# Memory rows turned by VectorE and transfers, the sixth feed-forward slice turned by VectorE alone, its gate and up products moved ahead of down 4

## The diff under test

`turn_memory` and `turn_last` go. The memory rows are turned as the first five hidden slices are: VectorE transposes squares (`memory_squares`), and sixteen transfers for each half move them (`M_SENT`); ScalarE then applies gain and bias from there one round later. The sixth hidden slice is turned by VectorE alone, with sixteen transposes, each of which reads 32 partitions and writes another group of 32. The four blocks of the sixth slice's gate and up products come before the down blocks of the fourth slice, and the fifth hidden slice has columns 4 to 7 of `h_hi` and `h_lo`, the sixth columns 0 and 1. The split of the memory rows into high and low parts and some small VectorE work move to later places.

```diff
@@ -63,10 +63,10 @@
     if n == 0 and kind != "D":
         return i + (4 if kind == "U" else 0)
     if kind == "D":
-        return 8 + 12 * n + 8 + i if n < 4 else 60 + i
+        return 8 + 12 * n + 8 + i if n < 3 else 56 + i if n == 3 else 60 + i
     if n < 5:
         return 8 + 12 * (n - 1) + (4 if kind == "U" else 0) + i
-    return 56 + i
+    return 52 + i
 
 
...
         hf, _ = region(2 * 512, 2, 512)
         h_quads = [region(ARENA - 8 * S if f < 2 else 16 * S, QUADS, 2, 4 * QUAD)[0] for f in range(4)]
         h_turned = [region(ARENA - 4 * S if f < 2 else 20 * S, QUADS, 2, 4 * QUAD)[0] for f in range(4)]
+        m_quads, m_turned = (region((11 + 4 * k) * S, QUADS, 2, 4 * QUAD)[0] for k in range(2))
+        h_last = [region(ARENA - 4 * S if f < 2 else 20 * S, 2, S)[0] for f in range(4)]
         diag, at = region(4 * 512, 2, P)
 
         p_raw, at = region(at, 2, S)
...
         FFN_AT = (FIRST["ffn1"], FIRST["ffn2"] + 2, FFN3, FFN4)
-        H_SENT = {FFN_AT[f] + ffn_place(*(("D", n - 1) if n else ("G", 1))) + RAW + RING: (f, n) for f in range(4) for n in range(TURNED)}
+        H_NEXT = (("G", 1), ("D", 0), ("D", 1), ("D", 2), ("G", 5))
+        H_SENT = {FFN_AT[f] + ffn_place(*H_NEXT[n]) + RAW + RING: (f, n) for f in range(4) for n in range(TURNED)}
+        M_SENT = {FFN_AT[0] + ffn_place("D", h + 1, 3) + RAW + RING: h for h in range(2)}
         AHEAD_AT = {FIRST["xa_q0"] + 4: (0, FIRST["mem1c"]), FIRST["xa_q1"] + 4: (1, FIRST["mem1e"])}
 
...
-
-            return h[:, 0:4, t * P:(t + 1) * P].rearrange("p c (q s) -> p q c s", s=QUAD)
+        def hidden_to(h, n, t):
+
+            c = H_AT[n]
+            return h[:, c:c + 4, t * P:(t + 1) * P].rearrange("p c (q s) -> p q c s", s=QUAD)
 
...
+                if b in M_SENT:
+                    h = M_SENT[b]
+                    sp.wait_ge(m_turn, 2 * h + 2)
+                    if h:
+                        sp.wait_ge(mem_g, 4)
                     for q in range(QUADS):
                         for r in range(QUADS):
-                            sp.dma_start(h_turned[f][r * QUAD:(r + 1) * QUAD, q, :, :], h_quads[f][q * QUAD:(q + 1) * QUAD, r, :, :]
-                                         ).then_inc(h_in, 16)
+                            sp.dma_start(m_turned[r * QUAD:(r + 1) * QUAD, q, :, :], m_quads[q * QUAD:(q + 1) * QUAD, r, :, :]
+                                         ).then_inc(m_in, 16)
...
             def memory_gain(h):
-                for c in range(4 * h, 4 * h + 4):
-                    act.wait_ge(mem_t, c // 2 + 1)
-                    nc.scalar.activation(mem_f[:, c, :], half(2 + c // 2 % 2, c), ACT.Identity, scale=col("mem_g", c),
+                act.wait_ge(m_in, MOVED * (h + 1))
+                for k in range(4):
+                    c = 4 * h + k
+                    nc.scalar.activation(mem_f[:, c, :].rearrange("p (t q s) -> p q t s", t=2, s=QUAD),
+                                         m_turned[:, :, :, k * QUAD:(k + 1) * QUAD], ACT.Identity, scale=col("mem_g", c),
                                          bias=col("mem_b", c)).then_inc(mem_g, 1)
...
                 def hidden_hi(n):
-                    act.wait_ge(h_in, 16 * QUADS * QUADS * (TURNED * f + n + 1))
-                    if n:
+                    act.wait_ge(h_in, MOVED * (TURNED * f + n + 1))
+                    if 1 <= n < 4:
                         done(b1 + ffn_place("D", n - 1, 3))
                     for t in range(2):
-                        nc.scalar.activation(hidden_to(h_hi, t), hidden_from(f, t), ACT.Copy).then_inc(f_hh, 1)
+                        nc.scalar.activation(hidden_to(h_hi, n, t), hidden_from(f, t), ACT.Copy).then_inc(f_hh, 1)
 
                 def last_hidden_hi():
-                    act.wait_ge(f_t, f + 1)
-                    nc.scalar.activation(flat(h_hi[:, 4:6, :]), PB[2][:, :], ACT.Copy).then_inc(f_hh, 1)
+                    act.wait_ge(h_end, f + 1)
+                    done(b1 + ffn_place("D", 3, 1))
+                    nc.scalar.activation(h_hi[:, 0:2, :], h_last[f], ACT.Copy).then_inc(f_hh, 2)
...
-                        if f == 0 and n == 4 and i == 1:
-                            memory_hi()
                     sig(n)
                     if n == 1:
                         hidden_hi(0)
                     for i in range(4):
                         behind(b1 + ffn_place("U", n, i))
-                    for i in range(4):
-                        behind(b1 + ffn_place("D", n - 1, i))
-                        if f == 0 and n in (2, 3) and i == 1:
-                            memory_gain(n - 2)
-                    hidden_hi(n)
-                behind(b1 + 56)
-                behind(b1 + 57)
-                behind(b1 + 58)
+                        if f == 0 and n in (3, 4) and i == 1:
+                            memory_gain(n - 3)
+                    if n < 4:
+                        for i in range(4):
+                            behind(b1 + ffn_place("D", n - 1, i))
+                        hidden_hi(n)
+                for i in range(3):
+                    behind(b1 + ffn_place("G", 5, i))
+                hidden_hi(4)
                 sig(5)
-                behind(b1 + 59)
-                behind(b1 + 60)
+                behind(b1 + ffn_place("G", 5, 3))
+                for i in range(3):
+                    behind(b1 + ffn_place("D", 3, i))
                 last_hidden_hi()
-                for i in range(61, 64):
+                behind(b1 + ffn_place("D", 3, 3))
+                if f == 0:
...
+            def squares_turned(dst, src):
+
+                return nc.vector.transpose(dst.rearrange("p r (c s) -> p c r s", s=QUAD),
+                                           src.rearrange("p (c r j) -> p c r j", r=QUADS, j=QUAD))
+
+            def memory_squares(h):
+
+                dve.wait_ge(mem_xn, 4)
+                if h:
+                    dve.wait_ge(m_in, MOVED)
+                for t in range(2):
+                    squares_turned(m_quads[:, :, t, :], mem_n[:, t, h * HALF:(h + 1) * HALF]).then_inc(m_turn, 1)
+
             def memory_lo():
                 for k in range(4):
...
-                    if TURNED * f + n:
-                        dve.wait_ge(h_in, 16 * QUADS * QUADS * (TURNED * f + n))
-                    for t in range(2):
-                        dve.wait_ge(f_h, 12 * f + 2 * n + t + 1)
-                        nc.vector.transpose(h_quads[f][:, :, t, :].rearrange("p r (c s) -> p c r s", s=QUAD),
-                                            hf[:, t, :].rearrange("p (c r j) -> p c r j", r=QUADS, j=QUAD)).then_inc(h_turn, 1)
+                    hidden_squares(n)
 
                 def last_hidden():
 
-                    dve.wait_ge(h_turn, 2 * TURNED * (f + 1))
                     for t in range(2):
                         dve.wait_ge(f_sg, 12 * f + 10 + t + 1)
                         times(hf[:, t, 0:S], PB[t][:, S:2 * S], t, sg[:, t, 0:S]).then_inc(f_h, 1)
+                    dve.wait_ge(f_h, 12 * (f + 1))
+                    for q in range(QUADS):
+                        for r in range(QUADS):
+                            src, dst = slice(q * QUAD, (q + 1) * QUAD), slice(r * QUAD, (r + 1) * QUAD)
+                            ins = nc.vector.transpose(h_last[f][dst, :, :].rearrange("p c (t q s) -> p t c q s", t=2, s=QUAD)[:, :, :, q, :],
+                                                      hf[src, :, 0:S].rearrange("p t (c r j) -> p t c r j", c=2, j=QUAD)[:, :, :, r, :])
+                    ins.then_inc(h_end, 1)
+
+                def hidden_squares(n):
+
+                    if TURNED * f + n:
+                        dve.wait_ge(h_in, MOVED * (TURNED * f + n))
+                    for t in range(2):
+                        dve.wait_ge(f_h, 12 * f + 2 * n + t + 1)
+                        squares_turned(h_quads[f][:, :, t, :], hf[:, t, :]).then_inc(h_turn, 1)
 
                 def hidden_lo(n):
                     for t in range(2):
-                        dve.wait_ge(f_hh, FFN_LO_ALL * f + 2 * n + t + 1)
-                        low(hidden_to(h_lo, t), hidden_from(f, t), hidden_to(h_hi, t), f_hl)
+                        dve.wait_ge(f_hh, 12 * f + 2 * n + t + 1)
+                        low(hidden_to(h_lo, n, t), hidden_from(f, t), hidden_to(h_hi, n, t), f_hl)
 
                 def last_hidden_lo():
-                    dve.wait_ge(f_hh, FFN_LO_ALL * (f + 1))
-                    low(flat(h_lo[:, 4:6, :]), PB[2][:, :], flat(h_hi[:, 4:6, :]), f_hl)
+                    dve.wait_ge(f_hh, 12 * (f + 1))
+                    nc.vector.tensor_tensor(h_lo[:, 0:2, :], h_last[f], h_hi[:, 0:2, :].bitcast(F32), ALU.subtract).then_inc(f_hl, 2)
 
                 for i in range(AHEAD if f >= 2 else 0, 4):
...
                         rope_tables()
-                    if f == 0 and n == 4:
-                        memory_lo()
-                    if f == 1 and n == 1:
-                        embedding_var()
                     if f == 1 and n == 4:
```

(125 more changed lines are left out.)

## The program it belongs to

```python
def swiglu(u, w_gate, w_up, w_down):
    return (jax.nn.silu(u @ w_gate) * (u @ w_up)) @ w_down

mem_n = layer_norm(mem, mem_ln_g_2, mem_ln_b_2)
for l in range(DEPTH_2):
    ...
    y = memory_cross_attention(x, mem_n, xa_wq[l], xa_wk[l], xa_wv[l], xa_wo[l])
    x = layer_norm(ALPHA * x + y, ln_xa_g[l], ln_xa_b[l])
    y = swiglu_ffn(x, ffn_wg[l], ffn_wu[l], ffn_wd[l])
```

## Baseline

| what | before |
|---|---|
| time, median of 3 runs | 1221.32 us (1221.22 to 1221.41) |
| the profiled execution's own time | 1221.92 us |
| its span in the profile | 1220.1 us |
| TensorE busy | 1210.9 us (99%), 6284 matmuls |
| TensorE weight loads busy | 1029.6 us (84%) |
| VectorE busy | 822.7 us (67%), 1226 instructions |
| ScalarE busy | 670.7 us (55%), 1037 instructions |
| mean granted TensorE clock | 0.999 |
| main DMA queue | 75888 packets, 229.00 MB, 54.6% of 16 engines |

### Profiler output for the unedited kernel

One profiled execution on the slowest core, in us unless ns is written; L12 is line 12 of the kernel. 1 busy time (PEld: TensorE's weight loads), 2 busy tenths in 40 slices (PEclk: granted clock), 3 DMA queues, 4 the chain that ended last, 5 costly groups with the idle time before them and its releaser, 6 DMA issues.

```text
span 1220.1 us, 16567 instructions
## 1 busy us (share of the span) xinstructions
PE 1210.9 (99%) x6284; PEld 1029.6 (84%) x6284; DVE 822.7 (67%) x1226; ACT 670.7 (55%) x1037; POOL 31.0 (3%) x36
## 2 busy tenths in 40 slices
PE   9999999999999999999999999999999999999997
PEld 8888888888887888899988888888888888888886
DVE  5765566878766666568999764765557674756555
ACT  7454546658574444454776645554445654744442
POOL 0000000010000000000001000000002000000000
PEclk9999999999999999999999999999999999999999
DMA  9776665452355666554444632676556443457662
GB/s 354 261 249 210 216 208 190 161 193 80 111 176 203 214 211 210 199 170 166 157 162 158 218 126 104 210 269 218 203 185 211 172 156 121 163 200 259 202 209 71
DMA packets 76255, 230.45 MB, mean 189 GB/s; under 512 B 11792, under 2 KB 23568, under 8 KB 75536
## 3 DMA queue, kind: packets, MB, share of 16 engines
q1 hardware_dynamic: 75888, 229.00, 54.6%
q10 hardware_dynamic: 288, 0.39, 0.1%
HBM read 217.81 MB, written 1.05 MB: 179 GB/s over the span
## 4 chain that ended last, share of the span: by engine, by line
PE 92%; DVE 6%; issue 1%; DMA 0%; ACT 0%; DVEq 0%; ACTq 0%
PE bank L2101 26%; PE bank L2103 26%; PE bank L2102 26%; PE bank L2153 2%; DVE arena L1915 2%; DVE w_lo L1249 1%; PE bank L2154 1%; PE bank L2498 1%; PE bank L2459 1%; DVE arena L1930 1%; PE bank L2324 1%; PE bank L2470 1%; PE bank L2491 1%; PE bank L2453 1%; PE bank L2134 1%
## 5 line engine op out<-in xcount | busy, mean ns | idle before, releaser
L1249 DVE TENSOR_TENSOR w_lo<-w_raw,w_hi 128x1024 fp32r<-128x1024 f32 x389 | 471.8, 1228 | 232.6 <-ACT w_hi L672 230.6
L672 ACT ACTIVATE w_hi<-w_raw 128x1024 fp32r<-128x1024 f32 x389 | 405.5, 1056 | 327.2 <-PE bank L2103 311.2
L2101 PE MATMUL bank<-w_hi,x_hl 128*128 128x512 f32 (+2 forms) x912 | 356.4, 391 | 0.7 <-DVE w_lo L1249 0.7
L2103 PE MATMUL bank<-w_hi,x_hl 128*128 128x512 f32 (+2 forms) x912 | 352.9, 387 | 0.0
L2102 PE MATMUL bank<-w_lo,x_hl 128*128 128x512 f32 (+2 forms) x912 | 352.7, 387 | 0.0
L2101 PEld LDWEIGHTS bank<-w_hi,x_hl 128*128 128x128 f32 x912 | 171.3, 188 | 35.5 <-issue 1.5
L2103 PEld LDWEIGHTS bank<-w_hi,x_hl 128*128 128x128 f32 x912 | 171.2, 188 | 35.0
L2102 PEld LDWEIGHTS bank<-w_lo,x_hl 128*128 128x128 f32 x912 | 171.4, 188 | 33.5
L2101 PE MATMUL bank<-w_hi,h_hi 128*128 128x512 f32 (+1 forms) x364 | 142.0, 390 | 0.0
L2103 PE MATMUL bank<-w_hi,h_lo 128*128 128x512 f32 (+1 forms) x364 | 141.3, 388 | 0.0
L2102 PE MATMUL bank<-w_lo,h_hi 128*128 128x512 f32 (+1 forms) x364 | 141.2, 388 | 0.0
(11 more groups left out here) (331 smaller groups left out, 1394.6 us busy)
## 6 DMA issues: line engine op xcount, KB each, us to landing
w_raw<-weights_d SPq DMA_DIRECT2D x394, 512.0 KB, 4.4
arena<-arena SPq DMA_DIRECT2D x320, 32.0 KB, 1.9
arena<-ln_rows_d SPq DMA_DIRECT2D x3, 1024.0 KB, 5.6
arena<-weights_d SPq DMA_DIRECT2D x4, 512.0 KB, 5.6
arena<-late_d SPq DMA_DIRECT2D x1, 1056.0 KB, 7.6
arena<-first_d SPq DMA_DIRECT2D x2, 512.0 KB, 5.6
xs<-x_d SPq DMA_DIRECT2D x2, 512.0 KB, 7.4
kv_mem<-mem_d SPq DMA_DIRECT2D x1, 1024.0 KB, 7.6
```

The lines of the kernel that those rows point to most:

```text
L672: nc.scalar.activation(w_hi[:, slot(b), :], w_raw[:, b % RAW, :], ACT.Copy).then_inc(hi_ready, 1)
L1249: nc.vector.tensor_tensor(w_lo[:, slot(b), :], w_raw[:, b % RAW, :], w_hi[:, slot(b), :].bitcast(F32), ALU.subtract).then_inc(lo_ready, 1)
L2101: nc.tensor.matmul(out, wh, xh, start=start, stop=False, skip_group_check=True)
L2103: return nc.tensor.matmul(out, wl, xh, start=False, stop=stop, skip_group_check=True)
```

## Expected

TensorE was taken to bound the kernel, busy 1210.9 of 1220.1 us. Taking 4.3 us off gave 1217.0 us; with 0.3 us kept back for small new gaps the forecast was 1217.3 us, between 1216.2 and 1219.3.

## Timing with the edit

The edit cost 1.1% of the run time.

The changed kernel took 1235.58 us (1232.18 to 1236.44, four runs) against 1221.27 us for the kernel before beside it, a ratio of 1.011 with a 95% interval of 1.0098 to 1.0122. It is 14.3 us slower; 4.0 us faster was forecast, and the range ended at 1219.3 us. The profiled execution took 1235.94 us, with a span of 1234.1 us and a mean granted clock of 0.993.

A forecast was written before the change was run, and what follows sets the result against it.

The forecast's parts named there:

- sum of what leaves TensorE: 32 transposes against the identity and one wait leave TensorE's queue, taking 4.3 us off, to 1217.0 us.
- the sixth slice's four turns: At the four feed-forwards, a group of four TensorE transposes each, priced at 0.44 us a group, 1.8 us in all.
- the memory's transposes: Sixteen TensorE transposes of the memory rows, estimated at the same rate as the sixth slice's, another 1.8 us.
- a wait for the embedding's sum: TensorE's wait of 0.7 us in the second feed-forward, expected to go since its consumer comes two blocks later.
- The step that failed: At each feed-forward's end: small transposes start with about 13 us in hand; no wait arises for the fifth slice's down product.
- five split blocks in hand: Weight blocks already split when the sixth slice's products are half done, about 2.8 us each, lasting TensorE about 13 us.
- The rival that was named: Small transposes at 0.69 us each hold VectorE 11 us at each of four ends, making 1225 us; slower had chance 0.03.
- the ring: Split weight blocks VectorE keeps ready for TensorE; in the rival they run out for about 2 us at each end.

The follow-up runs named there:

- The memory part alone: The kernel before with only the memory rows turned by VectorE and 32 transfers, their split moved ahead of the fifth slice's: 1219.56 us against 1221.59 us.

## Afterwards

### Why the prediction was wrong

The cause of the 14.3 us is that a wait for transfers and sixteen transposes came to stand one directly after the other in VectorE's order, with the next weight split behind both. ScalarE and VectorE work in order, and they also feed TensorE with split weights; while they wait or do other work, they split none. To put the sixth slice's gate and up products ahead of the fourth slice's down products, the change moved two things. The fifth slice's split, which needs transfers that have landed, came one block earlier in the stream, which made VectorE's wait there 6.75 instead of 3.68 us. And the three weight splits that had stood between it and the sixth slice's multiplication were gone, with the sixteen transposes, 5.06 us, added behind that multiplication.

At the end of the first feed-forward VectorE so split no weight from 158.5 to 172.5 us, 14.0 us, where the kernel before had 5.2. The four blocks that TensorE still had in hand at 158.5 us lasted 11.2 us, and it stood still from 169.7 to 173.8 us. Over the four feed-forwards TensorE waited 12.5 us and lost another 5.9 us to matmuls at its lower clock. Less the 3.8 us that the rest of the change brings, that is 14.6 us, near the measured 14.3.

With the fifth slice's split put behind the transposes and three blocks later, and the turned sixth slice in another buffer, the kernel took 1217.8 us. With that buffer and only the order of the two turned round, the transposes first and the wait after them, ScalarE still waited 4.76 us and the kernel took 1216.7 us. With the early wait kept and the sixth slice turned by TensorE, so that the transposes were gone, it took 1218.8 us. So neither the wait nor the transposes cost what was lost; their being in series did. The last two are single runs, but they lie over 13 us under the lowest time of the changed kernel, 1232.2 us. How much of it the one block alone would have cost, with the three weight splits left in between, was not run.

Point by point:

- The prediction's sum of what leaves TensorE was right in size: 0.44 us for each of the sixth slice's four turns, 1.8 us for the memory's transposes and 0.7 us for a wait for the embedding's sum, 4.3 us in all. The memory part alone measured 2.0 us, the 0.7 us wait went, and the whole was 3.8 us with the split put later and 4.9 us, in one run, with the transposes ahead of the wait.
- The step that failed: the prediction let the small transposes start with five split blocks in hand and about 13 us to spare, and put the wait for the fifth slice at nothing, since eight blocks still lie between its up and its down product. The eight blocks are the same, and in the changed kernel TensorE indeed never waited for the fifth slice. But ScalarE and VectorE wait where they come to the split in their own order. ScalarE's wait there went from 4.27 to 7.34 us, and the transposes started at 167.4 us, when TensorE had 2.3 us of work left.
- Even with the wait out of the way there are no 13 us. The transposes need the whole of the sixth slice's products, and not half of them, so another block is used before they start: with the wait behind them they started at 159.6 us, when TensorE had some 9.6 us in hand. That is still enough for 5.06 us of transposes.
- When the transfers land could have been read before. The kernel before has the same sixteen issues in a row, 10.87 us on SyncE's queue, and ScalarE's 20 waits for such transfers were 81.1 us in all. In both kernels they landed 13.6 us after the last square of that slice was turned.
- The sixteen transposes were estimated at 0.2 us each, some 3 us; they took 0.303 us each, 5.06 us in all. A quarter of the elements of the full transpose costs 44% of its 0.69 us. By itself this did no harm.
- The rival that was named was that each small transpose costs 0.69 us, VectorE is held for 11 us and the ring runs dry for 2 us at each end, which made 1225 us. The ring did run dry because VectorE was held, 14.0 us at the first end, but half of that was the wait, to which the rival gave no size, and the transposes were under half of what it took them for. TensorE stood still for 4.1, 2.9, 2.7 and 2.7 us. The prediction gave slower a chance of 0.03.
- The sum had no term for the clock. Three of the four gaps were followed by a stretch at 1.2 GHz, and these make up the 5.9 us.

On the transposes, the Trainium skill, page "VectorE: DVE Perf Modes", section "The TRN2 errata — SBUF-src ops pay a fixed extra latency per instruction", says that a large tile pays that latency once and many small tiles pay it per tile. The trace agrees: a transpose of 128 elements a partition took 0.303 us and one of 512 took 0.69 us, 2.3 times as much for four times the elements.

On the transfers, the page "Perfetto Trace Analysis" of the Trainium skill, section "What "DMA-bound" means", says that a DMA sequencer can be the limit by itself, its track solid with slices that are descriptor generation rather than data movement. This case's trace agrees: SyncE's queue was solid for 10.8 us over 512 KB, and between 160 and 164 us the DMA engines were busy 17% of the time.

### What to carry to other kernels

Where an engine both feeds the critical one in order and does side work, every wait in that side work is a hold on the feed. Before moving such work, find when its input really lands (issue time of a row of transfers included), and add up the wait and all that stands behind it until the next feed against what is in hand when the wait begins, which can be less than the depth of the ring. A consumer with blocks to spare says nothing about the place of the wait; if work that needs no transfer is at hand, put it ahead of the wait.

### What the runs showed of the hardware

- Issue time of small transfers: SyncE took 0.59 us for each transfer of 32 KB between partitions (median of 320) and 0.33 us for each weight load of 512 KB. A row of sixteen took 10.0 to 10.8 us to issue, and most landed 1.8 us after the last issue began.
- VectorE's transpose of 32 partitions by 128 float32 took 0.303 us, that of 128 partitions by 512 took 0.69 us.
- Gaps of nearly one length met different clocks. TensorE's four gaps at the ends were 4.5, 3.3, 3.1 and 3.1 us from the start of one matmul to the start of the next. After the first and the last the next matmuls ran at 1.2 GHz at once (granted clock 0.50); after the third, five ran at full speed before the clock fell; after the second it did not fall. In the three stretches nine, seven and six steps of 0.43 us followed each other, with single steps of other lengths at their edges, and the stretches cost 2.3, 1.7 and 1.7 us. Whether this varies between executions of one kernel was not profiled; the granted clock of the four runs lay between 0.993 and 0.997, and the time between 1232.2 and 1236.4 us, where the kernel before stays within 0.2 us in the same series, so it may.
